# A 12-stage transformer kernel: hybrid values with the values stationary in two column groups, and new orders of work in the sparse stages and turns

### Which function is being tuned?

```python
def first_block(x, mem, ...):
    for l in range(DEPTH):                      # DEPTH 2
        y = swiglu(rms_norm(x, ffn1_pre_g[l]), ffn1_w_gate[l], ffn1_w_up[l], ffn1_w_down[l])
        x = x + 0.5 * rms_norm(y, ffn1_post_g[l])
        y = hybrid_mixer(rms_norm(x, mix_pre_g[l]), w_in[l], ..., w_out[l])
        x = x + rms_norm(y, mix_post_g[l])
        y = memory_xattn(rms_norm(x, xa_pre_g[l]), rms_norm(mem, xa_mem_g[l]), xa_wq[l], xa_wk[l], xa_wv[l], xa_wo[l])
        x = x + rms_norm(y, xa_post_g[l])
        y = swiglu(rms_norm(x, ffn2_pre_g[l]), ...)
        x = x + 0.5 * rms_norm(y, ffn2_post_g[l])

# in hybrid_mixer: 8 heads of 64 in 2 groups, for the selected keys (s) and the window (w)
p_s = masked_softmax(s_s, dist_s >= 0)
o_s = jnp.einsum('bqgrm,bqgmd->bqgrd', p_s.astype(vs.dtype), vs)
...
p_w = masked_softmax(s_w, mask_w[None, :, None, None, :])
o_w = jnp.einsum('bqgrk,bkgd->bqgrd', p_w.astype(vw.dtype), vw)
o = gs[..., 0:1] * o_c + gs[..., 1:2] * o_s + gs[..., 2:3] * o_w

def second_block(x, positions, ...):
    for l in range(DEPTH):
        h = rms_norm_2(x, g_pre_mix[l])
        proj = h @ w_in[l]
        u_pool, q, k, v, iq, ik, iw = jnp.split(proj, SPLIT_POINTS, axis=-1)
        ...
        a_out = pool_mixer(u_pool, w_pool[l], pool_scale[l])
        b_out = dsa_attention(q, k, v, iq, ik, iw, topk)
        mix = jnp.concatenate([a_out, b_out], axis=-1) @ w_out[l]
        x = x + rms_norm_2(mix, g_post_mix[l])
        h = rms_norm_2(x, g_pre_ffn[l])
        x = x + rms_norm_2(jnp.square(jax.nn.relu(h @ w_ff1[l])) @ w_ff2[l], g_post_ffn[l])
```

### Which lines change?

In the hybrid stages two units (both head groups of one query tile and branch) are now a pair. `values(j)` holds 64 columns of values stationary for each group, in column group 0 or 64 of TensorE, and moves the turned probabilities, 512 columns at a time. ScalarE copies the result out of PSUM, `turn_back(j)` transposes it in four blocks, VectorE weighs 512 columns by the gates in place of 256, and GpSimd adds 512. In the sparse stages the normalizing of unit 2 moves from VectorE to ScalarE, the two pooled products are taken apart, and splits, shifts and turns of units change places. The first products of every turn wait for half an item where they waited for a whole one. The diff is cut: further small moves of splits beside these are left out.

```diff
@@ -651,11 +652,11 @@
                 power(rsum, rvar)
                 tt(rsum.rearrange("p (m h) -> p m h", m=2), rsum.rearrange("p (m h) -> p m h", m=2), bc(r2, 4), ALU.mult, ("ret_root", l))
-                for u, (m, g, br) in enumerate(HUNITS):
-                    om = O_[:, m * 512 + g * 256:m * 512 + g * 256 + 256].rearrange("p (h d) -> p h d", h=4)
-                    q.wait_ge(*dve.at("h_out", l, u))
-                    tt(om, om, tmp[:, (u % 2) * 256:(u % 2 + 1) * 256].rearrange("p (h d) -> p h d", h=4), ALU.add, ("h_sum", l, u))
-                    if u == 3:
+                for j in range(4):
+                    om = O_[:, (j // 2) * 512:(j // 2) * 512 + 512]
+                    q.wait_ge(*dve.at("h_out", l, j))
+                    tt(om, om, tmp, ALU.add, ("h_sum", l, j))
+                    if j == 1:
                         q.wait_ge(*dve.at("fin_var", l, 0))
                         power(rstd[:, 0:1], var[:, 0:1], ("fin_root", l, 0))
                 q.wait_ge(*dve.at("fin_var", l, 1))
...
@@ -787,8 +788,9 @@
                 post_square(s, 1, (1,))
                 split_to(i0 + 1)
                 row_square(s, 0)
+                split_to(i1 + 1, halves=1)
+                halves(s, 1, 0, 2)
                 split_to(i1 + 1)
-                halves(s, 1, 0, 2)
                 halves(s, 1, 1, 3)
                 row_square(s, 1)
                 split_to(i1 + 1)
...
@@ -955,28 +960,39 @@
                 q.wait_ge(*pe.at("g_r", l))
                 for m in range(2):
                     put(gr[:, m * 512:(m + 1) * 512], PS[:, m, :], ACT.Tanh, ("g_r", l, m), scale=r2h[:, m:m + 1])
+                def values(j):
+
+                    q.wait_ge(*pe.at("h_values", l, j))
+                    put(OT, PS[:, 2, :], ACT.Copy, ("h_values", l, j))
+
                 for u, (m, g, br) in enumerate(HUNITS):
+                    if u in (2, 4, 6):
+                        values(u // 2 - 1)
                     memory_piece(s, 2 * u)
                     q.wait_ge(*pe.at("h_turned", l, u, 0))
                     put(hPT[u % 2][:, 0:512], PS[:, 0, :], ACT.Copy, ("h_pt", l, u))
-                    if u in (1, 2, 3, 4, 5, 7):
+                    if u in (1, 3, 5):
                         take(s, *HSPLIT[u], 0)
-                    if u in (5, 6):
+                    if u == 7:
+
+                        split_to(number[s, HSPLIT[u][0], HSPLIT[u][1]], halves=1)
+                    if u == 5:
                         memory_piece(s, 2 * u + 1)
+                    middles = {4: lambda: memory_piece(s, 9), 6: lambda: halves(s + 0.5, 0, 0, 0)}
                     if u < 7:
-                        exps("h", l, u + 1, 128 * (HUNITS[u + 1][0] + 1), hP, 0.125)
-                    if u not in (5, 6):
+                        exps("h", l, u + 1, 128 * (HUNITS[u + 1][0] + 1), hP, 0.125, middles.get(u))
+                    if u not in (4, 5):
                         memory_piece(s, 2 * u + 1)
                     if u == 2:
+                        split_to(number[s, HSPLIT[u][0], HSPLIT[u][1]], halves=1)
                         for h in range(2):
                             halves(s + 0.5, h, 1, h)
+                    if u in (0, 2, 4, 6, 7):
+                        take(s, *HSPLIT[u], 0)
                     if u == 4:
                         fin(s, l, 0)
-                    if u == 6:
-                        halves(s + 0.5, 0, 0, 0)
-                    if u in (0, 6):
-                        take(s, *HSPLIT[u], 0)
+                values(3)
                 take(s, "w_out", 2, 0)
                 fin(s, l, 1)
                 take(s, "w_out", 3, 1)
...
@@ -1101,22 +1117,31 @@
                 natural((2, 3), U, "u")
                 turned(0)
                 turned(1)
-                for a in range(2):
+
+                def means(a):
                     q.wait_ge(*pe.at("means", l, a))
                     put(DT[:, a * 512:a * 512 + 512], PS[:, MEANBANK[a], :], ACT.Copy, ("means", l, a))
-                    if a == 0:
-                        halves(s + 0.5, 0, 1, SVALUE[0])
-                exps("s", l, 2, 256, sP, 1.0)
-                for a in range(2):
+
+                def pooled(a):
                     q.wait_ge(*pe.at("pooled", l, a))
                     for g in (2 * a, 2 * a + 1):
                         put(ahv[:, g, :], PS[:, POOLBANK[a], (g % 2) * 256:(g % 2) * 256 + 256], ACT.Copy,
                             ("pooled", l, g), scale=PSC[:, l * 4 + g:l * 4 + g + 1])
+
+                means(0)
+                halves(s + 0.5, 0, 1, SVALUE[0])
+                means(1)
+                pooled(0)
+                exps("s", l, 2, 256, sP, 1.0)
+                pooled(1)
+                q.wait_ge(*dve.at("s_den", l, 2))
+                for i in range(4):
+                    put(sP[0][:, i, :], sP[0][:, i, :], ACT.Copy, ("s_norm", l, 2) if i == 3 else ("s_norm", l, 2, i), scale=sden[:, 8 + i:9 + i])
                 take(s, "w_out2", 1)
                 turned(2)
+                split_to(number[s, "w_out2", 2] + AHEAD, halves=1)
                 exps("s", l, 3, 256, sP, 1.0)
                 unit(2)
-                take(s, "w_out2", 2)
                 post_square(s + 1, 0)
                 turned(3)
                 unit(3)
...
@@ -1519,14 +1550,13 @@
                     rcp(den[:, o:o + 4], den[:, o:o + 4])
                     tt(coef[:, o:o + 4], den[:, o:o + 4], gm[:, 4 * g:4 * g + 4, 1 + br], ALU.mult)
-                def value(u):
-                    o = 4 * (u % 2)
-                    q.wait_ge(*pe.at("h_values", l, u))
-                    if u >= 2:
-                        q.wait_ge(*pool.at("h_sum", l, u - 2))
-                    tt(tmp[:, (u % 2) * 256:(u % 2 + 1) * 256].rearrange("p (h d) -> p h d", h=4),
-                       PS[:, 2, (u % 2) * 256:(u % 2 + 1) * 256].rearrange("p (h d) -> p h d", h=4), bc(coef[:, o:o + 4], 64), ALU.mult,
-                       ("h_out", l, u))
+                def value(j):
+
+                    q.wait_ge(*pe.at("h_back", l, j))
+                    if j:
+                        q.wait_ge(*pool.at("h_sum", l, j - 1))
+                    tt(tmp.rearrange("p (g i d) -> p i g d", g=2, i=4), PS[:, 2, :].rearrange("p (i g d) -> p i g d", i=4, g=2),
+                       bc(coef.rearrange("p (g i) -> p i g", g=2), 64), ALU.mult, ("h_out", l, j))
                 head(0)
                 split_to(number[s, "wk", 0], halves=1)
...
@@ -1691,7 +1723,10 @@
                     w, o = 128 * (SUNITS[u][0] + 1), 4 * u
                     q.wait_ge(*act.at("s_exp", l, u, 3))
-                    rcp(sden[:, o:o + 4], sden[:, o:o + 4])
+                    rcp(sden[:, o:o + 4], sden[:, o:o + 4], *([("s_den", l, u)] if u == 2 else []))
+                    if u == 2:
+
+                        return
                     p = sP[u % 2][:, :, 0:w]
                     tt(p, p, bc(sden[:, o:o + 4], w), ALU.mult, ("s_norm", l, u))
...
@@ -1713,29 +1748,34 @@
                     maximum(u)
                 select(1, {3: lambda: normal(0), 4: lambda: normal(1)})
                 shift(2)
+                split_to(number[s, "u", 0] + AHEAD, halves=1)
+                halves(s + 0.5, 0, 1, SVALUE[0])
                 take(s, "u", 0)
-                halves(s + 0.5, 0, 1, SVALUE[0])
                 maximum(2)
-                take(s, "u", 1)
-                take(s, "w_out2", 0)
-                for a in range(2):
+
+                def pooled(a):
                     for g in (2 * a, 2 * a + 1):
                         q.wait_ge(*act.at("pooled", l, 2 * a + 1))
                         stt(alv[:, g, :], PS[:, POOLBANK[a], (g % 2) * 256:(g % 2) * 256 + 256], PSC[:, l * 4 + g:l * 4 + g + 1],
                             ahv[:, g, :].bitcast(F32), ALU.mult, ALU.subtract, ("pooled", l, g))
+
+                take(s, "u", 1)
+                pooled(0)
                 normal(2)
+                take(s, "w_out2", 0)
+                pooled(1)
                 split_to(number[s, "w_out2", 1] + AHEAD, halves=1)
                 shift(3)
                 maximum(3)
                 take(s, "w_out2", 1)
+                split_to(number[s, "w_out2", 2] + AHEAD, halves=1)
                 normal(3)
                 unit(2)
-                take(s, "w_out2", 2)
                 weigh(s + 1, 0)
                 renew(s + 1, 0, (0,))
                 unit(3)
                 renew(s + 1, 0, (1,))
-                take(s, "w_out2", 3)
+                split_to(number[s, "w_out2", 3] + AHEAD, halves=1)
             begin()
             for s in range(12):
...
@@ -1837,7 +1877,9 @@
                             outs = [(PS[:, m, 0:292], slice(0, 292)), (PS[:, 4 + m, 0:292], slice(292, 584))]
                         else:
                             outs = [(PS[:, m, 0:w], slice(0, w))]
-                        hi, lo = weights(n)
+
+                        q.wait_ge(*dve.at("lo_half" if kk < nk // 2 else "lo", n))
```

(108 more changed lines are left out.)

### What did one profiled run look like?

One profiled execution on the slowest core, in us unless ns is written; L12 is line 12 of the kernel. 1 busy time (PEld: TensorE's weight loads), 2 busy tenths in 40 slices (PEclk: granted clock), 3 DMA queues, 4 the chain that ended last, 5 costly groups with the idle time before them and its releaser, 6 DMA issues.

```text
span 1828.8 us, 27009 instructions
## 1 busy us (share of the span) xinstructions
PE 1814.9 (99%) x10466; PEld 1567.2 (86%) x10466; DVE 1308.2 (72%) x1728; ACT 1042.8 (57%) x1507; POOL 217.5 (12%) x264
## 2 busy tenths in 40 slices
PE   9999999999999999999999999999999999999998
PEld 7888899888888888889998888888878888878887
DVE  6776767776766776676787677667787667787665
ACT  6555545655555565455465665555665555665543
POOL 2010102110100011001021000002101111201110
PEclk9999999999999999999999999999999999999999
DMA  9586663363755467667345356555447564635662
GB/s 321 185 295 200 168 199 117 121 218 107 234 193 195 161 208 254 228 172 231 114 147 187 120 188 222 177 185 179 157 139 230 184 193 167 223 127 185 194 195 70
DMA packets 228034, 338.04 MB, mean 185 GB/s; under 512 B 22519, under 2 KB 172161, under 8 KB 227906
## 3 DMA queue, kind: packets, MB, share of 16 engines
q1 hardware_dynamic: 220178, 307.06, 51.5%
q0 software_dynamic: 7728, 29.26, 4.8%
HBM read 335.25 MB, written 1.05 MB: 184 GB/s over the span
## 4 chain that ended last, share of the span: by engine, by line
PE 91%; DVE 6%; ACT 2%; issue 1%; DMA 0%; DVEq 0%; ACTq 0%
PE ps L1753 89%; PE ps L1758 3%; DVE wlo L1139 1%; ACT region L715 1%; ACT whi L715 1%; DVE xn L1139 1%; DVE region L1147 0%; DVE ahl L1139 0%; DVE region L1671 0%; DVE region L1139 0%; DVE small L1155 0%; DVE mlo L1139 0%; DVE sm L1669 0%; ACT ahl L715 0%; DVE xs L1147 0%
## 5 line engine op out<-in xcount | busy, mean ns | idle before, releaser
L1139 DVE TENSOR_TENSOR wlo<-raw,whi 128x1024 fp32r<-128x1024 f32 (+1 forms) x456 | 556.9, 1221 | 175.3 <-ACT whi L715 139.9
L715 ACT ACTIVATE whi<-raw 128x1024 fp32r<-128x1024 f32 (+1 forms) x456 | 479.8, 1052 | 70.6 <-PE ps L1753 32.0
L1753 PE MATMUL ps<-ahl,whi 128*128 128x512 f32 (+1 forms) x1824 | 415.8, 356 | 0.0
L1753 PEld LDWEIGHTS ps<-ahl,whi 128*128 128x128 f32 x1824 | 316.5, 190 | 42.6
L715 ACT ACTIVATE region<-ps 128x512 f32<-128x512 f32 (+3 forms) x260 | 151.1, 581 | 309.6 <-PE ps L1753 243.2
L1753 PE MATMUL ps<-whi,ahl 128*128 128x512 f32 (+2 forms) x944 | 299.7, 385 | 2.6 <-DVE ahl L1147 1.2
L1753 PE MATMUL ps<-ahl,wlo 128*128 128x256 f32 x1520 | 255.5, 282 | 0.0
L1753 PEld LDWEIGHTS ps<-ahl,wlo 128*128 128x128 f32 x1520 | 224.1, 191 | 11.9
L1753 PEld LDWEIGHTS ps<-whi,ahl 128*128 128x128 f32 x944 | 174.1, 188 | 39.7 <-DVE ahl L1139 3.5
L1139 DVE TENSOR_TENSOR mlo<-raw,mhi 128x1024 fp32r<-128x1024 f32 (+2 forms) x132 | 162.1, 1228 | 44.4 <-ACT mhi L715 34.6
L1753 PE MATMUL ps<-whi,hhi 128*128 128x512 f32 x472 | 185.6, 393 | 0.0
(11 more groups left out here) (172 smaller groups left out, 2354.2 us busy)
## 6 DMA issues: line engine op xcount, KB each, us to landing
raw<-w_ff SPq DMA_DIRECT2D x64, 1024.0 KB, 5.5
raw<-ffn_w_down SPq DMA_DIRECT2D x44, 1024.0 KB, 4.9
raw<-ffn_w_gate SPq DMA_DIRECT2D x40, 1024.0 KB, 5.2
raw<-ffn_w_up SPq DMA_DIRECT2D x40, 1024.0 KB, 5.6
raw<-w_in SPq DMA_DIRECT2D x34, 1024.0 KB, 6.1
raw<-w_out SPq DMA_DIRECT2D x16, 1024.0 KB, 4.9
raw<-xa_wk SPq DMA_DIRECT2D x8, 1024.0 KB, 5.2
raw<-xa_wv SPq DMA_DIRECT2D x8, 1024.0 KB, 5.0
```

The lines of the kernel that those rows point to most:

```text
L715: e.activation(o, i, f, **kw).then_inc(*act.did(*names))
L1139: e.tensor_tensor(o, a, b, op).then_inc(*dve.did(*names))
L1753: m = e.matmul(o, l, r, start=start, stop=stop)
```

### How long did it take before?

| | |
|---|---|
| time, median of 3 runs | 1830.75 us (1830.61 to 1831.82) |
| profiled execution | 1830.61 us, span 1828.8 us |
| TensorE (PE) busy | 1814.9 us, 99% |
| weight loads (PEld) busy | 1567.2 us, 86% |
| VectorE (DVE) busy | 1308.2 us, 72% |
| ScalarE (ACT) busy | 1042.8 us, 57% |
| GpSimd (POOL) busy | 217.5 us, 12% |
| granted TensorE clock | full in all 40 slices |
| chain that ended last | PE 91%, DVE 6%, ACT 2%, issue 1% |

### What did the forecast say?

TensorE was taken to bound the kernel, busy 1814.9 of 1828.8 us. Savings of 8.7 us on hybrid values and 2.5 us of waits, less 1 us for VectorE, gave 1830.75 - 10.2 = 1820.5 us, range 1814.5 to 1826.5 us.

### Did it help?

Change in run time: -0.26%.

The kernel after takes 1826.14 us as the median of 9 runs (1825.75 to 1827.19), the kernel before 1830.77 us beside it; the ratio is 0.9974 with a 95% interval of 0.9965 to 0.9983. The change makes the kernel 4.6 us faster, where 10.2 us were forecast.

A forecast was written before the change was run, and what follows sets the result against it.

The forecast's parts named there:

- The hybrid values: Two hybrid stages: 192 value records (23.3 us) become 48 (10.3 us) plus 32 transposes back (4.3 us), saving 8.7 us on TensorE.
- the two column groups run side by side: Hybrid values on TensorE: two groups overlap, so 48 records at 0.43 us each, halved, take 10.3 us.
- come back through VectorE: Beside hybrid units: VectorE rises from 87% to about 95% busy; waits for shifts, maxima and splits may return, 1 us off.
- the waits: 2.5 us for sparse stages' low halves and 1.1 us for ScalarE's split before hybrid values; 2.5 of 3.6 us counted gone.
- The strongest way to slower: Hybrid values: groups don't overlap (1.6 us more), eight pairs wait about 0.6 us each for the copy; 1837 us.

### Why was the prediction wrong?

The direction was right, and the size was not: the kernel went from 1830.77 to 1826.14 us, 4.6 us faster, where the prediction had 10.2 us and 1820.5 us, with a range from 1814.5 to 1826.5 us whose slow end it just met.

The main cause of the 4.6 us is the work on the hybrid stages: with the hybrid edits alone the kernel took 1827.44 us, 3.3 us under the one before. With the new orders of the sparse stages and the turns alone it took 1829.13 us, 1.6 us less, in an interval that just reaches no change; 1.2 us of this are one order of ScalarE in the turns (1827.34 us with it put back in the kernel after). No run separates the pairs from the splits that the hybrid edits also move. By the distances below, an estimate, about half of the 3.3 us is the pairs' and the other half one wait in each hybrid stage, which a moved split takes away.

**The hybrid values were forecast to give 8.7 us, and the term was too large by a factor of two.** The forecast took the busy time of a group (over its count, where a count changed) as what it costs: 23.3 us for the values before, and 10.3 us for the values and 4.3 us for the transposes back after. But the busy time of each run of matmuls includes the end of its last one, which the next matmul covers. What a run costs is the distance from its start to the start of the work behind it. Before, for a unit with one key tile and for one with two:

```profile
307.84 1.00 PE L1753 MATMUL ps<-region 128*128 128x64 f32 x8
308.65 0.36 PE L1753 MATMUL ps<-mhi,whi 128*128 128x256 f32 x1
...
342.46 1.89 PE L1753 MATMUL ps<-region 128*128 128x64 f32 x16
344.16 0.48 PE L1753 MATMUL ps<-whi,mhi 128*128 128x512 f32 x1
```

After, for a pair of each kind, and a unit's eight transposes with the four transposes back of a pair:

```profile
306.83 1.08 PE L1793 MATMUL ps<-region 128*64 128x512 f32 x4
307.84 0.38 PE L1793 MATMUL ps<-mhi,whi 128*128 128x256 f32 x1
...
340.96 1.94 PE L1793 MATMUL ps<-region 128*64 128x512 f32 x8
342.83 0.50 PE L1793 MATMUL ps<-whi,mhi 128*128 128x512 f32 x1
...
345.69 1.47 PE L1798 MATMUL ps<-cs,region 128*128 128x128 f32 x12
346.92 0.48 PE L1793 MATMUL ps<-whi,mhi 128*128 128x512 f32 x1
```

Two units with one key tile (8 records each) cost 2 x 0.81 = 1.62 us, their pair 1.01 us and the transposes back 0.44 us (1.23 us for twelve, against 0.79 for eight before), so that pair gives 0.2 us at most. Two units with two key tiles cost 2 x 1.70 = 3.40 us, their pair 1.87 + 0.44 us, which gives 1.1 us. A stage has two pairs of each kind. Over both stages the values before thus cost 20.1 us and not 23.3, the pairs 11.5 us and not 10.3, and the transposes back 3.5 us and not 4.3, which leaves 5.0 us. Some 0.1 us goes where each of the eight pairs begins (the one at 306.83 us starts 0.21 us behind the record ahead, where 0.12 us is usual there): near 4.3 us in place of 8.7. That the two column groups run side by side held: eight records of 512 columns take 1.87 us, 0.23 us each, against the forecast 0.215.

The Trainium skill says that packing along columns runs the tiles together and gives 2.38 times the speed with three tiles of 32 columns and 512 moving columns (page "TensorE: Matmul & The Clock Gate", section "Measured speedup vs the span model"); the trace agrees for two groups, with 0.07 us for a record of 128 columns in two groups against 0.14 us at full width. The Trainium skill also warns that, for judging how close a kernel is to its limit, matmul busy time "is a bad metric, because matmuls are pipelined" (page "Perfetto Trace Analysis", in its opening note); this case agrees that it misleads, here as a price, with 1.00 us busy for a run that costs 0.81 us.

**That some of it would come back through VectorE, for 1 us, was right in kind and wrong in place and size.** The forecast looked at the units, where it saw VectorE rise from 87% to 95% busy; it rose to 89% (22.29 of 25 us). Most of the loss comes at the end of the stage. TensorE ends the last values 3.1 us earlier than before (the work behind them starts at 358.60 in place of 361.74 us; 0.3 us of this the kernel had ahead of the stage), but they must now be copied by ScalarE, transposed back behind twelve other matmuls, weighed by VectorE, and added by GpSimd in 1.28 us in place of 0.74, and ScalarE's square of the sum starts at 364.19 us against 364.29 before. Behind this the input of the next stage comes too late, and TensorE loses about 0.9 us a stage at the turn. With the last pair's transposes back moved ahead by six matmuls and nothing else changed, the kernel took 1824.30 us: those 1.8 us were lost there.

**Of the waits, the forecast counted 2.5 us as gone; this was right for the hybrid stages and wrong for the sparse ones.** The wait ahead of the last hybrid values, 0.55 us in the profile, is gone; counted by distances it was 0.8 us, in each of two stages. The forecast, with the profile, put it down to ScalarE's split. But by the code the values wait for two copies of the turned probabilities and for VectorE's weighing of the unit before, and for no split. ScalarE's copy had ended at 357.66 us and the weighing at 359.02 us; VectorE's copy ended last, at 359.81 us, 0.15 us ahead of TensorE's start (in the second stage also 0.15 us, 982.29 and 982.44). Before:

```profile
359.12 0.69 DVE L1151 COPY region<-ps 128x512 f32<-128x512 f32 x1
...
359.96 1.97 PE L1753 MATMUL ps<-region 128*128 128x64 f32 x16 [0.55 <-ACT whi L715]
```

and VectorE's copy after:

```profile
354.07 0.69 DVE L1176 COPY region<-ps 128x512 f32<-128x512 f32 x1 [1.55 <-PE ps L1798]
```

Before, it stood behind a split of weights that takes VectorE 2.56 us, and the hybrid edits put that split behind the copy:

```diff
                         cp(hPT[u % 2][:, 512:1024], PS[:, 1, :], ("h_pt", l, u))
...
+                    if u in (5, 7):
+                        take(s, *HSPLIT[u - 1], 0)
...
-                    take(s, *HSPLIT[u], 0)
+                    if u not in (2, 4, 6):
+                        take(s, *HSPLIT[u], 0)
```

By the trace and the code the 1.6 us of both stages come from this order and not from the pairs, but no run moves the split alone.

In the sparse stages the wait booked at 1.2 us in each went too, but others came: 0.9 us for low halves of weights and 1.0 us for the next stage's input in each. VectorE is busy for 13.46 of the 15 us from 1345 to 1360 us in the kernel after, so there an earlier start of one operation is a later one of another, and the stretches with the sparse stages took 287.19 and 283.43 us against 287.14 and 283.44 before. That VectorE's load sets these waits was shown by relieving it: with the low halves of the sparse output weights computed for a quarter of the columns, the kernel took 1824.09 us, and with those of the two weight items behind as well, 1822.14 us; the new waits went one after the other, and the 4.0 us all lie in the sparse stretches.

**The turns had no term in the sum.** The forecast looked only for idle time in the list of waits, and the turns' waits are nearly hidden there: in a turn between feed-forward stages the last transposes and the product behind them start 0.83 us apart before and 0.35 us after, a wait that is booked as 0.23 us and costs 0.5 us. ScalarE now gives the activations' high half before the second half of a weight, in that turn 0.64 us earlier, and the turns around the feed-forward and memory stages give 1.2 us. With that order put back the kernel took 1827.34 us, 1.2 us more.

The strongest way to slower, column groups that don't overlap and a wait in every pair, did not come.

By this count the hybrid edits alone should give 4.3 + 1.6 - 1.8 = 4.1 us, and they gave 3.3. The rest fits transposes inside the units: in the kernel after, three groups of them in each hybrid stage start 0.1 to 0.2 us late, one of them 0.5 us, by distances 1.3 us in both stages together, where the kernel before has no such delay. What these transposes wait for was not tried, so this part stays open.

### What carries over to other kernels?

Price a run of pipelined matmuls by the distance from its start to the next start, not by busy time over count, and size waits by how much that distance grows; busy time hides up to some 0.25 us of each. Before a saving on the bounding engine is booked, follow the last of the changed work through the other engines to the end of its stage: a form that lets TensorE end its last products 3 us earlier but adds a copy, a transpose and a longer addition behind its last result gives part of it back there. Where the second engine has hardly a pause, moving its operations moved the wait, and less work removed it; here no run tried to move work behind the point that sets the end. And where an instruction waits for several engines, look up in the code which they are before a wait is put down to the one that the profile names.

### What did the runs show that was not expected?

A pair of units with the values stationary hardly pays with one key tile (1.01 + 0.44 us against 1.62) and pays with two (1.87 + 0.44 against 3.40), since the transposes back cost the same for both. And a wait booked as 0.79 us costs 0.95 (1.18 us between starts where 0.23 is usual), one of 0.32 costs 0.46 and one of 0.16 costs 0.32: in each the part under the end of the matmul ahead is not booked.
